# Splitting each product of the experts' down projection into two column halves of the TensorE array

## The chip, the cores and the metric

The kernel runs on 1 core of one Trainium2 chip. Its metric is the device time of one execution in microseconds (us). The kernel before takes 5473.53 us, the median of 3 runs (5473.13 to 5476.16 us).

## What is computed

One step of a hybrid backbone over 256 context tokens and 2048 latent tokens (2304 in all), model width 1024. A layer has a modulated RMSNorm, an input projection, two token mixers (a gated linear recurrence and a pooling mixer), a merge, and then a mixture of experts: each token goes to 4 of 32 experts. The change lies in the experts alone:

```python
gu = lax.ragged_dot(xs, w_gate_up, sizes) + b_gate_up[e_sorted]
gate = jnp.minimum(gu[:, :D_FF].astype(jnp.float32), SWIGLU_LIMIT)
up = jnp.clip(gu[:, D_FF:].astype(jnp.float32), -SWIGLU_LIMIT, SWIGLU_LIMIT)
act = ((up + 1.0) * gate * jax.nn.sigmoid(SWIGLU_ALPHA * gate)).astype(h.dtype)
out = lax.ragged_dot(act, w_down, sizes) + b_down[e_sorted]
```

`act` is a row of 1024 values per token and chosen expert, `w_down[e]` is 1024 x 1024. The last product is the down projection; its bias is added in a later stage.

## The kernel before

**Stages.** The program runs its stages one after the other: modulation, norm, input projection, recurrence (`stage_scan`), its output, pooling, merge, dispatch, experts (`stage_experts`), combine. Every engine has an instruction stream of its own, and semaphores tie the streams together.

**Blocks.** The dispatch sorts the (token, expert) pairs by expert into blocks of 128 rows; a block belongs to one expert. This input has 86 blocks. `experts` walks over the 32 experts and calls `step(B, e, nxt)` for each block B; `nxt` is the expert of the next block. Where `nxt` is another expert, the block is called a change of expert here; ScalarE (ACT) and VectorE (DVE) then also split the next expert's 12 weight chunks into a high and a low f16 part (`split`).

**Products.** Values are kept as f16 pairs, high and low. Each product of 128 x 128 by 128 x 512 is three matmuls: high by high, low by high, high by low. A matmul loads a stationary operand into the 128 x 128 array (the weight load) and streams a moving operand of 512 columns past it.

**One block on TensorE (PE)**, in the order written by hand in `step`:

- `up(B, e, 2)`, `act_T(B, 0)`, `up(B, e, 3)`: gate and up products of the second half of the hidden width. Each `up` begins with one bias matmul that contracts over 64 rows alone (L1953), then has 24 matmuls (L1955 to L1957). `act_T` is 8 transposes of the activation (L1965).
- `down(0, 0)`: 12 matmuls of the down projection into the first PSUM bank of `po` (L1972 to L1974). Stationary is `aT` (the activation, 128 contraction rows by 128 tokens), moving are 512 columns of `w2h` or `w2l`.
- `x_transposes(B + 1)`: 16 transposes of the next block's tokens (L1938).
- `down(0, 1)`: 12 matmuls into the second bank of `po`.
- `up(B + 1, nxt, 0)`, `act_T(B, 1)`, `up(B + 1, nxt, 1)`: the next block's first products. `up(.., 0)` waits for `xT_r`, the copy of the transposed tokens that ACT makes (`x_T`, L1838).
- `down(1, 0)`, `down(1, 1)`: 24 matmuls with the other half of the hidden width. After them ACT scales `po` into `out` (L1873) and GpSimd (POOL) adds it to the result in memory.

So the 48 down matmuls of a block stand in three runs: 12, 12 and 24. A run of 12 has transposes behind it, the other two have an `up`, which starts with the 64-row bias matmul.

**Other users of part of the array.** In `stage_scan` line 808 is a matmul of 32 stationary columns (a quarter of the array's columns) by 128 moving f32 columns; four heads go to the same quarter one after the other, then four for the other direction to another quarter. Line 795 is a matmul of 32 contraction rows. The trace holds two records for each of these f32 matmuls.

Of the kernel before, what the change touches and what calls it, by code (L numbers as in the profile page):

```python
# [1692 lines left out]
def stage_experts(nc, io, keep):  # L1693
# [7 lines left out]
    with ExitStack() as ctx:  # L1701
# [4 lines left out]
        w2h, w2l = sb("e_w2h", [P, KD, D], F16), sb("e_w2l", [P, KD, D], F16)  # L1706
# [6 lines left out]
        aT = sb("e_aT", [P, 2, 8, P], F16)  # L1713
# [3 lines left out]
        po = ctx.enter_context(nc.psum_tensor("e_po", [P, D], F32))  # L1717
# [16 lines left out]
        def experts(eng, step):  # L1734

            def one(e, nxt):
                first = eng.value_load(blocks[0:1, 0, bass.ds(e, 1)], min_val=0, max_val=MAX_BLOCKS - 1)
                last = eng.value_load(blocks[0:1, 1, bass.ds(e, 1)], min_val=0, max_val=MAX_BLOCKS - 1)
                with eng.If(first < last):
                    with eng.Fori(first, last) as B:  # L1740
                        step(B, e, e)
                step(last, e, nxt)

            with eng.Fori(0, E - 1) as e:
                one(e, e + 1)
            one(E - 1, None)
# [9 lines left out]
        with nc.Block() as blk:  # L1756

            @blk.sync
            def _(sp):
                sp.dma_start(idb[:], io["ident16"]).then_inc(consts, 16)  # L1760
                sp.dma_start(sel[:], io["expert_select"]).then_inc(consts, 16)
                for half in range(2):
                    sp.dma_start(bias[half * E:(half + 1) * E], io["b_gate_up"]).then_inc(consts, 16)

                def load(e, c):

                    sp.wait_ge(wl_ready, e * CHUNKS + c + 1)
                    if c < 8:
                        src = io["w_gate_up"][bass.ds(e * 8 + c, 1)].rearrange("o p n -> (o p) n")
                    else:  # L1770
                        src = io["w_down"][bass.ds(e * 4 + c - 8, 1)].rearrange("o p n -> (o p) n")
                    sp.dma_start(raw[:, c % RING], src).then_inc(raw_in[c % RING], 16)
                with sp.Fori(0, E) as e:
                    for c in range(CHUNKS):
                        load(e, c)
# [156 lines left out]
            @blk.tensor  # L1932
            def _(pe):
                def x_transposes(B):
                    pe.wait_ge(x_in, B * 16 + 16)
                    for p in range(2):
                        for k in range(KD):
                            mm = nc.tensor.transpose(px[p][:, bass.ts(k, P)], xraw[:, bass.ts(p * KD + k, P)], idb[:])  # L1938
                        mm.then_inc(tx[p], 1)

                def up(B, e, n):

                    p = n // 2
                    if n % 2 == 0:
                        pe.wait_ge(wl_ready, e * CHUNKS + 4 * p + 4 + RING)

                        pe.wait_ge(g1_used[p], B + 1)
                    if n == 0:
                        for q in range(2):
                            pe.wait_ge(xT_r[q], B + 1)  # L1950
                    pe.sem_inc(tick_pe, 1)
                    cols = bass.ds((n % 2) * F + p * 512, 512)
                    nc.tensor.matmul(pg[n][:], sel[:, bass.ds(e, 1)].to_broadcast([2 * E, P]), bias_hl[:, cols], start=True, stop=False)  # L1953
                    for k in range(KD):
                        nc.tensor.matmul(pg[n][:], xT[:, k], w1h[:, n, k], start=False, stop=False)  # L1955
                        nc.tensor.matmul(pg[n][:], xT[:, KD + k], w1h[:, n, k], start=False, stop=False)  # L1956
                        mm = nc.tensor.matmul(pg[n][:], xT[:, k], w1l[:, n, k], start=False, stop=(k == KD - 1))  # L1957
                    if n % 2:
                        mm.then_inc(g1[p], 1)

                def act_T(B, p):
                    pe.wait_ge(al_r[p], B + 1)
                    for q in range(2):
                        for k in range(4):
                            mm = nc.tensor.transpose(px[p][:, bass.ts(q * 4 + k, P)], ahl[:, p, q, bass.ts(k, P)], idb[:])  # L1965
                    mm.then_inc(ta[p], 1)

                def down(p, n):
                    cols = bass.ts(n, 512)
                    for k in range(4):  # L1970
                        wk = 4 * p + k
                        nc.tensor.matmul(po[:, cols], aT[:, p, k], w2h[:, wk, cols], start=(p == 0 and k == 0), stop=False)  # L1972
                        nc.tensor.matmul(po[:, cols], aT[:, p, 4 + k], w2h[:, wk, cols], start=False, stop=False)  # L1973
                        mm = nc.tensor.matmul(po[:, cols], aT[:, p, k], w2l[:, wk, cols], start=False, stop=(p == 1 and k == 3))  # L1974
                    return mm

                def step(B, e, nxt):
                    up(B, e, 2)
                    act_T(B, 0)
                    up(B, e, 3)  # L1980
                    pe.wait_ge(aT_r[0], B + 1)
                    pe.wait_ge(wl_ready, e * CHUNKS + 10 + RING)

                    pe.wait_ge(g2_used, B + 1)
                    down(0, 0)
                    if nxt is not None:
                        x_transposes(B + 1)
                    down(0, 1).then_inc(d0, 1)
                    if nxt is not None:
                        up(B + 1, nxt, 0)  # L1990
                    act_T(B, 1)
                    if nxt is not None:
                        up(B + 1, nxt, 1)
                    pe.wait_ge(aT_r[1], B + 1)
                    pe.wait_ge(wl_ready, e * CHUNKS + CHUNKS + RING)
                    down(1, 0)
                    down(1, 1).then_inc(g2, 1)

                for p in range(2):
                    pe.sem_inc(ta[p], 1)  # L2000
                    pe.sem_inc(g1_used[p], 1)
                pe.sem_inc(g2, 1)
                pe.sem_inc(g2_used, 1)
                pe.wait_ge(consts, 64)
                x_transposes(0)
                pe.wait_ge(bias_r, 1)
                up(0, 0, 0)
                up(0, 0, 1)
                experts(pe, step)
# [256 lines left out]
```

## Time and profile before

| | us |
|---|---|
| median of 3 runs | 5473.53 |
| the profiled execution: its own time | 5473.0 |
| its span, first to last instruction | 5471.3 |
| expert stage: first bias product, start of the last `out` | 2326.5, 5356.9 |
| mean granted TensorE clock over the span | 0.947 |

The profile is of one execution. In its tables PE is the matmul stream, PEld the weight loads, which run beside it. A matmul's recorded duration holds its latency through the array, so durations of neighbours overlap: the rate is read from the distance between starts. A granted clock of 1.00 is the 2.4 GHz level of TensorE, 0.50 the 1.2 GHz level.

### The profile page before, as it was taken

The numbers are of one execution on the slowest core, as the hardware profiler recorded it, in microseconds if no ns is written. First come the engines' busy times: TensorE is split into PE (matmuls) and PEld (weight loads), VectorE is DVE, ScalarE is ACT, GpSimd is POOL, SyncE is SP. The second block draws the span as 40 slices with busy tenths as digits, with TensorE's granted clock in tenths as the row PEclk, the third lists the DMA queues.
The fourth block names the chain that finished last, engine by engine and source line by source line (L and its number), as shares of the span: only waits on it lengthen the run. The fifth ranks groups of instructions, "written<-read, shape, count | busy, mean of one in ns | idle before, by whom it ended". The sixth has DMA issues, their size and how long they took to land. (4 is left out here: it accounts for less than half of the span.)

```text
span 5471.3 us, 74498 instructions
## 1 busy us (share of the span) xinstructions
PE 5022.9 (92%) x27587; PEld 2697.6 (49%) x27588; DVE 2484.5 (45%) x3331; ACT 1921.6 (35%) x2246; POOL 500.4 (9%) x672
## 2 busy tenths in 40 slices
PE   6899999978856999599999999999999999999996
PEld 5455554457745666244444444444444444444442
DVE  3110000069876555755433435553555535335436
ACT  3222222134421111144433434553455534335332
POOL 0000000012210000000111010011011110011101
PEclk8899999989956999799999999999999999999995
DMA  3221111132155432355433436553555536335426
GB/s 124 73 75 75 71 66 71 68 97 81 59 185 186 143 138 100 152 191 197 149 123 123 154 122 208 201 204 116 190 201 202 204 122 205 116 104 191 143 76 228
DMA packets 245256, 756.67 MB, mean 138 GB/s; under 512 B 36528, under 2 KB 121712, under 8 KB 190864
## 3 DMA queue, kind: packets, MB, share of 16 engines
q1 hardware_dynamic: 204304, 583.44, 29.4%
q0 software_dynamic: 38304, 163.07, 10.8%
q10 hardware_dynamic: 2592, 9.44, 0.4%
q8 instruction: 31, 0.51, 0.0%
q14 instruction: 25, 0.20, 0.0%
HBM read 615.35 MB, written 140.54 MB: 138 GB/s over the span
## 5 line engine op out<-in xcount | busy, mean ns | idle before, releaser
L1955 PE MATMUL e_pg<-e_w1h,e_xT 128*128 128x512 f16 x2752 | 1049.2, 381 | 0.0
L1956 PE MATMUL e_pg<-e_w1h,e_xT 128*128 128x512 f16 x2752 | 1045.1, 380 | 0.0
L1957 PE MATMUL e_pg<-e_w1l,e_xT 128*128 128x512 f16 x2752 | 1044.9, 380 | 0.0
L1891 DVE SCALAR_TENSOR_TENSOR e_w1l<-e_raw,e_w1h 128x2048 f16<-128x2048 f32 x256 | 574.8, 2288 | 288.2 <-ACT e_w1h L1820 288.2
L1897 DVE TENSOR_SCALAR e_gt<-e_pg 128x512 f32<-128x512 f32 x172 | 118.4, 688 | 1117.4 <-PE e_pg L1957 1117.4
L470 PE MATMUL p_acc<-hT_hi,p_wh 128*128 128x512 f16 (+1 forms) x1440 | 516.3, 359 | 12.7 <-DVE p_wl L433 12.7
L1972 PE MATMUL e_po<-e_w2h,e_aT 128*128 128x512 f16 x1376 | 521.5, 379 | 1.1 <-ACT e_aT L1834 1.1
L1974 PE MATMUL e_po<-e_w2l,e_aT 128*128 128x512 f16 x1376 | 521.5, 379 | 0.0
L1973 PE MATMUL e_po<-e_w2h,e_aT 128*128 128x512 f16 x1376 | 521.5, 379 | 0.0
L471 PE MATMUL p_acc<-hT_lo,p_wh 128*128 128x512 f16 (+1 forms) x1440 | 516.3, 359 | 0.0
L472 PE MATMUL p_acc<-hT_hi,p_wl 128*128 128x512 f16 (+1 forms) x1440 | 516.2, 358 | 0.0
L1820 ACT ACTIVATE e_w1h<-e_raw 128x2048 f16<-128x2048 f32 x256 | 475.0, 1908 | 1.6 <-DMA e_raw<-w_gate_up 1.6
L1955 PEld LDWEIGHTS e_pg<-e_w1h,e_xT 128*128 128x128 f16 x2752 | 268.9, 98 | 363.8 <-issue 80.6
L1957 PEld LDWEIGHTS e_pg<-e_w1l,e_xT 128*128 128x128 f16 x2752 | 269.8, 98 | 326.4 <-issue 2.7
L1956 PEld LDWEIGHTS e_pg<-e_w1h,e_xT 128*128 128x128 f16 x2752 | 270.0, 98 | 285.2 <-issue 1.9
L1824 ACT ACTIVATE e_sg<-e_gt 128x512 f32<-128x512 f32 x172 | 108.3, 630 | 783.5 <-DVE e_gt L1897 783.5
L1834 ACT COPY e_aT<-e_px 128x1024 f16<-128x1024 f16 x172 | 173.6, 1009 | 565.2 <-PE e_px L1965 565.2
L433 DVE SCALAR_TENSOR_TENSOR p_wl<-p_raw,p_wh 128x1024 f16<-128x1024 f32 x36 | 44.1, 1225 | 592.6 <-ACT p_wh L383 591.4
L1891 DVE SCALAR_TENSOR_TENSOR e_w2l<-e_raw,e_w2h 128x2048 f16<-128x2048 f32 x128 | 290.2, 2288 | 50.6 <-ACT e_w2h L1820 50.6
L1791 POOL DMA_INDIRECT ffn<-e_out,e_dcur x86 | 150.2, 1747 | 1710.5 <-ACT e_out L1873 1710.5
L406 ACT ACTIVATE p_ob<-p_acc 128x512 f32<-128x512 f32 (+1 forms) x140 | 77.6, 554 | 515.8 <-PE p_acc L472 515.7
L1820 ACT ACTIVATE e_w2h<-e_raw 128x2048 f16<-128x2048 f32 x128 | 240.2, 1900 | 2.3 <-DMA e_raw<-w_down 2.3
(295 smaller groups left out, 6796.8 us busy)
## 6 DMA issues: line engine op xcount, KB each, us to landing
e_raw<-w_gate_up SPq DMA_DIRECT2D x256, 1024.0 KB, 6.7
e_raw<-w_down SPq DMA_DIRECT2D x128, 1024.0 KB, 5.9
proj<-p_ob POOLq DMA_DIRECT2D x36, 1152.0 KB, 4.7
p_raw<-w_in SPq DMA_DIRECT2D x36, 512.0 KB, 4.0
g_sg<-proj SPq DMA_DIRECT2D x9, 2048.0 KB, 11.0
o_w<-w_ada SPq DMA_DIRECT2D x8, 2048.0 KB, 7.9
ffn<-d_clear SPq DMA_DIRECT2D x19, 512.0 KB, 5.2
n_x<-x SPq DMA_DIRECT2D x18, 512.0 KB, 3.7
```

The lines of the kernel that those rows point to most:

```text
L470: nc.tensor.matmul(acc[:, g, 0:n], wh[:, u, k], hi[:, k, t0:t0 + n], start=(k == 0), stop=False)
L471: nc.tensor.matmul(acc[:, g, 0:n], wh[:, u, k], lo[:, k, t0:t0 + n], start=False, stop=False)
L472: mm = nc.tensor.matmul(acc[:, g, 0:n], wl[:, u, k], hi[:, k, t0:t0 + n], start=False, stop=(k == KD - 1))
L1820: nc.scalar.mul(w_part(c, True), raw[:, c % RING], W_SCALE).then_inc(wh_ready, 1)
L1834: nc.scalar.copy(flatk(aT, p), px[p][:]).then_inc(aT_r[p], 1)
L1891: nc.vector.scalar_tensor_tensor(w_part(c, False), raw[:, c % RING], W_SCALE, w_part(c, True), ALU.mult, ALU.subtract).then_inc(wl_ready, 1)
L1955: nc.tensor.matmul(pg[n][:], xT[:, k], w1h[:, n, k], start=False, stop=False)
L1956: nc.tensor.matmul(pg[n][:], xT[:, KD + k], w1h[:, n, k], start=False, stop=False)
L1957: mm = nc.tensor.matmul(pg[n][:], xT[:, k], w1l[:, n, k], start=False, stop=(k == KD - 1))
L1972: nc.tensor.matmul(po[:, cols], aT[:, p, k], w2h[:, wk, cols], start=(p == 0 and k == 0), stop=False)
L1973: nc.tensor.matmul(po[:, cols], aT[:, p, 4 + k], w2h[:, wk, cols], start=False, stop=False)
L1974: mm = nc.tensor.matmul(po[:, cols], aT[:, p, k], w2l[:, wk, cols], start=False, stop=(p == 1 and k == 3))
```

## The change

In `down`, each of the three matmuls of a step k becomes two, one for tokens 0 to 63 and one for tokens 64 to 127. The stationary operand of each has 64 columns, which take one column half of the array, and each writes 64 partitions of the same PSUM bank. The moving operand is the same for both. Contraction rows, moving columns, start and stop flags and the semaphore increment behind the last matmul are as before.

```diff
                     for k in range(4):
                         wk = 4 * p + k
-                        nc.tensor.matmul(po[:, cols], aT[:, p, k], w2h[:, wk, cols], start=(p == 0 and k == 0), stop=False)
-                        nc.tensor.matmul(po[:, cols], aT[:, p, 4 + k], w2h[:, wk, cols], start=False, stop=False)
-                        mm = nc.tensor.matmul(po[:, cols], aT[:, p, k], w2l[:, wk, cols], start=False, stop=(p == 1 and k == 3))
+                        for at, w, first, last in ((k, w2h, p == 0 and k == 0, False), (4 + k, w2h, False, False),
+                                                   (k, w2l, False, p == 1 and k == 3)):
+                            for half in range(2):
+                                rows = slice(64 * half, 64 * half + 64)
+                                mm = nc.tensor.matmul(po[rows, cols], aT[:, p, at, rows], w[:, wk, cols], start=first, stop=last)
                     return mm
```

On PE, at the end of `down(0, 0)`, the 16 transposes of the next tokens and the start of `down(0, 1)`, the order before is (`e_po` is `po`, `e_px` takes the transposes):

```order
L1972 MATMUL e_po<-e_w2h,e_aT 128x512
L1973 MATMUL e_po<-e_w2h,e_aT 128x512
L1974 MATMUL e_po<-e_w2l,e_aT 128x512
L1935 ISA
L1938 MATMUL e_px<-e_idb,e_xraw 128x128 x16
L1972 MATMUL e_po<-e_w2h,e_aT 128x512
L1973 MATMUL e_po<-e_w2h,e_aT 128x512
L1974 MATMUL e_po<-e_w2l,e_aT 128x512
```

and in the change, at the same place:

```order
L1976 MATMUL e_po<-e_w2h,e_aT 64x512 x4
L1976 MATMUL e_po<-e_w2l,e_aT 64x512 x2
L1935 ISA
L1938 MATMUL e_px<-e_idb,e_xraw 128x128 x16
L1976 MATMUL e_po<-e_w2h,e_aT 64x512 x4
L1976 MATMUL e_po<-e_w2l,e_aT 64x512 x2
```

Each matmul of 128 output rows stands as two of 64 rows, the halves taking turns; the transposes stay between the runs, at the full size. On PE, at the end of `up(.., 1)` and the start of `down(1, 0)`, the change has:

```order
L1955 MATMUL e_pg<-e_w1h,e_xT 128x512
L1956 MATMUL e_pg<-e_w1h,e_xT 128x512
L1957 MATMUL e_pg<-e_w1l,e_xT 128x512
L1997 REGISTER_ALU
L1976 MATMUL e_po<-e_w2h,e_aT 64x512 x4
L1976 MATMUL e_po<-e_w2l,e_aT 64x512 x2
```

A full matmul now stands directly ahead of a half one; nothing else moved on any engine.

## Rows read from the trace of the kernel before

**Rows 1.** Busy time by engine, expert stage: us, busy (instructions), granted clock.

```profile
core 0: us, PE busy (x) PEld busy (x) DVE busy (x) ACT busy (x) POOL busy (x), PEclk, DMA share, GB/s
2488.00:5356.00 2868.00, 2828.22 (x14713) 1315.14 (x14712) 1336.19 (x1172) 1235.67 (x1087) 281.30 (x326) 1.00 0.47 157
```

**Rows 2.** Waits of PE, 2340 to 5360 us: total us, times, longest us.

```profile
PE e_pg L1953 <- ACT e_xT L1838: 45.8, 31, 5.8
PE e_px L1965 <- DVE e_ahl L1906: 2.8, 1, 2.8
PE e_po L1972 <- ACT e_aT L1834: 1.1, 1, 1.1
```

**Rows 3.** Timeline of PE, down(1, 0) and down(1, 1): start us, us.

```profile
3503.67 0.38 PE L1972 MATMUL e_po<-e_w2h,e_aT 128*128 128x512 f16 x1
...
3508.63 0.38 PE L1974 MATMUL e_po<-e_w2l,e_aT 128*128 128x512 f16 x1
3508.95 0.39 PE L1953 MATMUL e_pg<-e_bias_hl,e_sel 64*128 64x512 f16 x1
3509.26 0.39 PE L1955 MATMUL e_pg<-e_w1h,e_xT 128*128 128x512 f16 x1
3509.49 0.38 PE L1956 MATMUL e_pg<-e_w1h,e_xT 128*128 128x512 f16 x1
```

**Rows 4.** The instructions on tile e_po: duration ns min/median/max, first and last start.

```profile
L1972 PEld LDWEIGHTS e_po<-e_w2h,e_aT x1376: 95/98/98, 2355.9 to 5355.8; 128*128 128x128 f16 x197
L1972 PE MATMUL e_po<-e_w2h,e_aT x1376: 379/379/389, 2356.1 to 5356.0; 128*128 128x512 f16 x197
L1873 ACT ACTIVATE e_out<-e_po,wts x86: 1093/1113/1114, 2379.3 to 5356.9; 128x1024 f32<-128x1024 f32 x86
```

**Rows 5.** The 32-column matmuls of the recurrence, tile s_op, line 808: duration ns.

```profile
L808 PEld LDWEIGHTS s_op<-s_S,s_qh x1152: 106/110/111, 1149.0 to 1489.6; 128*32 128x32 f32 x192
L808 PE MATMUL s_op<-s_S,s_qh x1152: 272/273/298, 1149.0 to 1489.7; 128*32 128x128 f32 x192
```

**Rows 6.** Timeline of PE in the recurrence, around line 808.

```profile
1307.37 0.38 PE L795 MATMUL s_up<-s_v,s_khT 32*128 32x128 f32 x2
1307.68 0.30 PE L808 MATMUL s_op<-s_S,s_qh 128*32 128x128 f32 x1
...
1307.68 0.52 PE L808 MATMUL s_op<-s_S,s_qh 128*32 128x128 f32 x3
...
1313.90 2.46 PE L808 MATMUL s_op<-s_S,s_qh 128*32 128x128 f32 x32
```

**Rows 7.** Line 808 alone, slices of 0.11 us: matmul records that touch each.

```profile
1307.91:1308.02 0.11, 0.11 (x3) 0.11 (x2) 1.00 0.00 0
1308.35:1308.46 0.11, 0.11 (x6) 0.11 (x4) 1.00 0.00 0
```

**Rows 8.** Timeline of PE in the recurrence, matmuls of two row groups taking turns.

```profile
1306.26 0.27 PE L795 MATMUL s_up<-s_v,s_khT 32*128 32x128 f32 x1
1306.26 0.27 PE L795 MATMUL s_trp<-s_v,s_khT 32*128 32x128 f32 x1
1306.37 0.27 PE L795 MATMUL s_up<-s_v,s_khT 32*128 32x128 f32 x1
1306.37 0.27 PE L795 MATMUL s_trp<-s_v,s_khT 32*128 32x128 f32 x1
```

**Rows 9.** The 32-row matmuls of line 795: duration ns min/median/max.

```profile
L795 PE MATMUL s_trp<-s_v,s_khT x576: 270/270/372, 1146.3 to 1484.2; 32*128 32x128 f32 x192
```

**Rows 10.** Timeline of one block at a change of expert: DVE, PE and ACT.

```profile
3025.54 4.49 DVE L1891 SCALAR_TENSOR_TENSOR e_w1l<-e_raw,e_w1h 128x2048 f16<-128x2048 f32 x2 [1.38 <-ACT e_w1h L1820]
3029.95 0.69 DVE L1897 TENSOR_SCALAR e_gt<-e_pg 128x512 f32<-128x512 f32 x1
...
3027.88 0.38 PE L1957 MATMUL e_pg<-e_w1l,e_xT 128*128 128x512 f16 x1
...
3033.34 1.92 ACT L1838 COPY e_xT<-e_px 128x1024 f16<-128x1024 f16 x2
...
3035.69 0.39 PE L1953 MATMUL e_pg<-e_bias_hl,e_sel 64*128 64x512 f16 x1 [1.37 <-ACT e_xT L1838]
```

**Rows 11.** Busy time by engine during the recurrence, columns as in rows 1.

```profile
1149.00:1490.00 341.00, 302.96 (x2987) 269.40 (x2986) 306.25 (x811) 147.80 (x304) 75.15 (x68) 0.99 0.24 73
```

## The prediction
> **What bounds the kernel now.** I read three views. First the busy times by engine in the expert stage [rows 1]: PE is busy for 2828 of 2868 us at a granted clock of 1.00, the 2.4 GHz level; DVE, ACT and POOL are busy for half of it or less. So in this stage PE sets the time, and a busy PE with overlapping records still has to be asked for its rate. That is in the timeline [rows 3]: the first and the last of the 24 matmuls of `down(1, 0)` and `down(1, 1)` start 4.96 us apart, 23 steps of 0.2157 us. A matmul with its weight load costs 0.2157 us of PE, although its record lasts 0.379 us [rows 4], and the load's own record of 0.098 us [rows 4] adds nothing to the step: it lies beside the matmul before it. Third, the waits of PE [rows 2]: one kind matters, 31 waits of `up(.., 0)` for ACT's copy of the transposed tokens, 45.8 us in all, the longest 5.8 us, so about 1.33 us for each of the other 30. The rest of the stage is a dense stream. What the change does to PE's stream is therefore paid in full, except where one of those 31 waits stands behind it.
>
> **What the change removes and adds.** It removes 48 matmuls of 128 columns in each of the 86 blocks [rows 4], 4128 in all, and adds 8256 of 64 columns, with as many weight loads. Each half still streams 512 moving columns, so each still needs about 0.2157 us of its column half. The whole question is whether the two halves run at the same time, and what it costs to go from the whole array to halves and back.
>
> **Do two column groups run at once?** The recurrence shows it, with quarters. Where matmuls of one quarter stand alone, a slice of 0.11 us is touched by 3 records, each about 0.273 us long; where a second quarter is at work too, by 6 [rows 5, 7]. A single quarter steps by about 0.11 us: three matmuls take 0.52 us from the first start to the last end [rows 6], and without the last one's own 0.273 us and the first one's extra 0.025 us (298 less 273 ns) [rows 5] two steps are left, 0.22 us. At that step 32 of them would need 31 x 0.11 + 0.27 + 0.025 = 3.7 us; they took 2.46 us [rows 6], since the hand-written order gives each quarter eight records in a row and only part of them meet. Two row groups that take turns one by one, as the halves do in the change, start in pairs: two at 1306.26 and two at 1306.37 us, 0.11 us a pair, the step of one [rows 8]. A quarter reads 128 f32 columns, 512 bytes per partition, in 0.11 us, and a half will read 512 f16 columns, 1024 bytes, in 0.2157 us: the same rate of two moving streams has been borne. So I take **no extra time per pair** in the steady part of a run. The ends: nothing, and 0.01 us a pair, the rounding of [rows 8]; below nothing is excluded, because a half still streams 512 columns at the clock it already has [rows 1]. The Trainium skill ("TensorE: Matmul & The Clock Gate", section "Measured speedup vs the span model") puts each further tile of a pack about 4 ns behind the one before; if every pair paid that, the sum below would be 16.5 us higher by it. The pairs of [rows 8] repeat at one step, so I don't add it.
>
> **The way in and out of halves.** No row shows a whole-array matmul followed by a 64-column one. The nearest are matmuls on part of the array's rows or columns:
>
> - From the whole array to the 64-row bias matmul the step is 3508.95 - 3508.63 = 0.32 us instead of 0.216, and from there back 0.31, then 0.23 us [rows 3]: 0.10 us to go in, 0.10 us to come out and 0.01 us behind it for the load that no longer lies beside a matmul.
> - From 32 rows to 32 columns in the recurrence: two records starting at 1307.37 last 0.38 us together, so the second starts at 1307.48; line 808 starts at 1307.68 [rows 6]. That is 0.20 us instead of 0.11, so 0.09 us.
> - The first load of such a run stands exposed: line 808's longest record is 298 against 273 ns [rows 5], 25 ns for 32 columns; line 795's 372 against 270 ns [rows 9], 102 ns for 128 columns. For 64 columns both give 0.05 us in proportion. The two halves lie in different columns, so I take their loads as simultaneous.
>
> So an entry costs 0.10 + 0.05 = **0.15 us** (ends 0.09 + 0.025 = 0.115 and, loads one after the other, 0.10 + 0.10 = 0.20), and an exit to whole-array matmuls 0.10 + 0.01 = **0.11 us** (ends 0.09 and, with the second half 0.05 us behind, 0.16). A block has three runs, so three entries. `down(0, 0)` ends in transposes of the whole array: one exit, new in 85 blocks. The other two runs end in the 64-row bias matmul, which already pays 0.10 us today, so their exits are costed at nothing; the cover is the switch that stands there in [rows 3], and if leaving halves cost 0.05 us more than leaving the whole array, 172 exits would add 8.6 us. Sum: 86 x 3 x 0.15 + 85 x 0.11 = 38.7 + 9.4 = 48.1 us.
>
> **What the waits give back.** At a change of expert [rows 10], DVE works on two weight splits from 3025.54, and starts on PE's finished product at 3029.95 only, though PE's last matmul of it started at 3027.88; ACT's copies come at 3033.34 behind that, and PE starts the next `up` at 3035.69 after waiting 1.37 us. This chain hangs on the splits, not on `down(0, 0)` and `down(0, 1)`, which PE runs meanwhile. So what the change adds in these two runs (two entries and an exit, 0.15 + 0.11 + 0.15 = 0.41 us) comes out of the wait in 31 blocks: 31 x 0.41 = 12.7 us. The rest of the wait, about 0.9 us, stays. No work on another engine grows; ACT's read of `po` is signalled by the last half, and the later stages are as before.
>
> **Sum.** 48.1 - 12.7 = 35.4 us on the profiled execution's own 5473.0 us (its span is 5471.3, with 1.7 us around it): **5508 us**. The median of the runs is 0.5 us from that execution, so no correction. By the low ends: 86 x 3 x 0.115 + 85 x 0.09 - 31 x 0.32 = 27 us, 5500 us. By the high ends: 86 x 3 x 0.20 + 85 x 0.16 - 31 x 0.56 = 48 us, and 0.01 us for each of the 4128 pairs, 41 us less 7 us in the 31 waits: 5555 us. The forecast's own range is 5500 to 5555.
>
> **Rivals.**
>
> - *No drain between the whole array and halves (not slower).* At both switches that the rows show, into the bias matmul and into line 808, the number of contraction rows changes [rows 3, 6]. If PE need only empty when the row groups change, a half, which keeps all 128 rows, follows at once, its load hides beside the matmul before, and entries and exits cost 0. It decides at the step from the last `up` matmul to the first half: 0.216 us instead of about 0.32. Time: 5473 us. Against it: all switches seen cost 0.09 to 0.10 us whatever they switch. Chance 0.08.
> - *The halves run one after the other.* In the recurrence the two quarters write different PSUM tensors; the halves write the same bank. If one bank takes one stream, 4128 more steps of 0.2157 us are 890 us, all 45.8 us of waits less, 48 us of entries: about 5473 + 890 + 48 - 45 = 6366 us. For it: no row has two column groups in one bank. Against it: the halves write different partitions, and the streams overlap elsewhere [rows 6, 7]. Chance 0.09.
> - *Loads of halves are exposed in every pair.* If a half's load can't lie beside the other half's matmul, every pair pays 0.05 us (both at once) to 0.10 us: 206 to 413 us, plus 48 and less 41 us of waits: 5686 to 5893 us. Against it: line 808 steps by 0.11 us with a load for each, where an exposed one costs 25 ns more [rows 5, 6], and the loads of today hide within the same rows [rows 3, 4]. The Trainium skill speaks for this one ("TensorE: Matmul & The Clock Gate", section "The mechanism"): a weight load overlaps matmuls in flight only where its row group differs, and both halves use all rows. The trace disagrees for a single quarter; for alternating halves no run here shows it yet. Chance 0.07.
>
> **Numbers.** The forecast has 0.76. A measurement of this kernel can tell about 0.2%, 11 us, from no change. Within 11 us lies the no-drain case: same 0.08. Nothing in the rows makes the kernel over 11 us faster; 0.02 is left for what they don't show. Slower: 0.90. The range takes the forecast's own range and the no-drain case, with 5 us above it for a dearer switch, and leaves out the two dear rivals: 5470 to 5560.
>
> **What would show it right or wrong.** Right: halves start in pairs a few ns apart, the pairs 0.216 us apart; the first half of a run starts about 0.31 us after the last whole matmul; the transposes start about 0.1 us late; the 30 waits shrink from 1.33 to about 0.9 us; the granted clock stays 1.00. Pairs 0.43 us apart would mean halves in turn, 0.27 to 0.32 us exposed loads, 0.22 us from whole to half no drain. A clock below 1.00 in the stage would make the sum wrong altogether; the recurrence held 0.99 with its quarters [rows 11].

## The result and the profile after

The changed kernel takes 5508.38 us, the median of 3 runs (5506.48 to 5509.54), against 5473.53 before: a ratio of 1.0061 with a 95% interval of 1.0043 to 1.0079, 34.9 us slower. The forecast was 5508 us. The median fell on it, but not all terms of the sum did: one was too large and others were missing, and these errors cancel.

The profiled execution took 5509.54 us, with a span of 5507.9 us against 5471.3. First the busy times in the expert stage (columns as in [rows 1]):

```profile
2488.00:5390.00 2902.00, 2869.82 (x18660) 1355.93 (x18660) 1339.86 (x1173) 1242.25 (x1089) 292.93 (x326) 1.00 0.47 155
```

PE still bounds the stage at a granted clock of 1.00. Its waits, against the first row of [rows 2]:

```profile
PE e_pg L1953 <- ACT e_xT L1838: 34.4, 31, 5.2
PE e_px L1965 <- DVE e_ahl L1906: 3.9, 1, 3.9
```

The waits for the copied tokens are the same 31 and 11.4 us shorter in all. The instructions on `e_po`, against [rows 4]:

```profile
L1976 PEld LDWEIGHTS e_po<-e_w2h,e_aT x5504: 106/110/111, 2359.9 to 5393.5; 128*64 128x64 f16 x197
L1976 PE MATMUL e_po<-e_w2h,e_aT x5504: 378/379/404, 2359.9 to 5393.7; 128*64 128x512 f16 x197
L1976 PE MATMUL e_po<-e_w2l,e_aT x2752: 378/379/380, 2360.4 to 5394.0; 128*64 128x512 f16 x197
```

There are 8256 halves instead of 4128 whole matmuls, each half of the same 379 ns, and the longest 404: 25 ns for an exposed load of 64 columns. The timeline of PE at a change of expert and then through one block, to be laid beside [rows 3]:

```profile
2992.45 0.38 PE L1976 MATMUL e_po<-e_w2l,e_aT 128*64 128x512 f16 x2
2992.93 0.38 PE L1953 MATMUL e_pg<-e_bias_hl,e_sel 64*128 64x512 f16 x1
...
3537.04 0.38 PE L1957 MATMUL e_pg<-e_w1l,e_xT 128*128 128x512 f16 x1
3537.35 0.62 PE L1976 MATMUL e_po<-e_w2h,e_aT 128*64 128x512 f16 x4
3537.80 0.38 PE L1976 MATMUL e_po<-e_w2l,e_aT 128*64 128x512 f16 x2
3538.02 0.38 PE L1976 MATMUL e_po<-e_w2h,e_aT 128*64 128x512 f16 x2
...
3539.32 0.60 PE L1976 MATMUL e_po<-e_w2h,e_aT 128*64 128x512 f16 x4
3539.75 0.38 PE L1976 MATMUL e_po<-e_w2l,e_aT 128*64 128x512 f16 x2
3540.06 1.07 PE L1938 MATMUL e_px<-e_idb,e_xraw 128*128 128x128 f16 x16
3541.06 0.62 PE L1976 MATMUL e_po<-e_w2h,e_aT 128*64 128x512 f16 x4
...
3543.46 0.38 PE L1976 MATMUL e_po<-e_w2l,e_aT 128*64 128x512 f16 x2
3543.77 0.39 PE L1953 MATMUL e_pg<-e_bias_hl,e_sel 64*128 64x512 f16 x1
```

A row of x2 is one pair: two halves in 0.38 us, the record of one. Pairs follow at 3537.80 and 3538.02, 0.22 us apart. The first half stands 0.31 us behind the last whole matmul (3537.04 to 3537.35), the transposes 0.31 us behind the last pair (3539.75 to 3540.06) and the bias matmul 0.31 us behind it (3543.46 to 3543.77), as in [rows 3]. A first row of four halves lasts 0.62 us and a later one 0.60: the load that lies bare. And at 2992.93 a bias matmul starts 0.48 us behind the last pair (2992.45), where a change of expert follows.

Where the time went, from the distances between all starts on PE in the stage, before and after (median distance in ns, sum over all in us):

```
step                                      count   before  after   more, us
whole up -> first half                      171     216     309    +16.0
transpose -> first half                      85      56     149     +7.9
first pair -> second pair of a run          257     216     237     +5.4
other steps from pair to pair, second halves                        +1.7
last pair -> transposes                      86     216     312     +8.2
first -> second transpose behind them        86      56      66     +0.9
waits for xT before up(.., 0)                31                    -11.4
last pair -> bias at a change of expert      30     312     475     +4.9
first wait for ahl                            1                     +1.1
```

The last block has no next tokens to transpose, so its first two runs are one: 257 runs in all. The terms make 34.7 us; the stage, from its first to its last matmul, grew by 34.2 us (3043.7 to 3078.0). The other 2.4 us of the span lie in stages that the change doesn't touch: the first matmul of the expert stage started at 2312.7 us before and at 2316.0 after, and between 2309.9 and 2320.1 us in the traces of the experiments, so nothing shows this part to be the change's. Nor is the first wait for `ahl` shown to be: it is 2.8 us before, 3.9 after and 1.9 to 4.1 in the experiments.

### The profile page after: what moved, and what is told of

Its sections match the earlier page's. It is cut to its first block and busy times, and to the rows that moved or that the text cites. A ratio compares the mean times of both kernels' runs of the same rounds, so it can differ in the third digit from the quotient of the medians.

```text
span 5507.9 us, 82754 instructions
## 1 busy us (share of the span) xinstructions
PE 5065.4 (92%) x31715; PEld 2741.0 (50%) x31716; DVE 2485.3 (45%) x3331; ACT 1924.9 (35%) x2246; POOL 512.7 (9%) x672
## 5 line engine op out<-in xcount | busy, mean ns | idle before, releaser
L1976 PE MATMUL e_po<-e_w2h,e_aT 128*64 128x512 f16 x5504 | 829.3, 381 | 1.1 <-ACT e_aT L1834 1.1
L1976 PE MATMUL e_po<-e_w2l,e_aT 128*64 128x512 f16 x2752 | 526.1, 379 | 0.0
L1976 PEld LDWEIGHTS e_po<-e_w2h,e_aT 128*64 128x64 f16 x5504 | 289.8, 110 | 312.0 <-issue 46.6
```

Of the source, the lines that this page charges most:

```text
L1976: mm = nc.tensor.matmul(po[rows, cols], aT[:, p, at, rows], w[:, wk, cols], start=first, stop=last)
```

## The experiments

**The theory** after the first comparison: the price is that of going between the whole array and a part of it; pairs cost nothing; at a change of expert something else is added. **Rivals:** a price for each pair; a price of leaving halves that hides elsewhere. The first four kernels ran beside the kernel before on one chip (its median there 5474.11 us, 14 runs), the last four on another occasion (5475.55 us, 13 runs).

**One pair in a run** keeps the ways in and out and takes nearly all pairs away.

```diff
-                            for half in range(2):
-                                rows = slice(64 * half, 64 * half + 64)
+                            halves = 2 if k == 0 and at == k and w is w2h and (p, n) != (1, 1) else 1
+                            for half in range(halves):
+                                rows = slice(P // halves * half, P // halves * (half + 1))
```

> Only the first product of down(0,0), of down(0,1) and of down(1,0) is two halves; the other 45 products of a block are whole, so a block has 3 pairs instead of 48, but 3 ways in and 3 ways out. Theory (the price is that of going between the whole array and halves): each way in 0.118 us (0.093 for the step and 0.025 for the exposed load, as measured in the changed kernel), each way out 0.106; 86 x 3 x 0.224 = 57.8 us, of which the 31 waits for xT give back 31 x 0.448 = 13.9: about 44 us over the kernel before, 5517 us, more than the changed kernel's 5508. The steps at a change of expert from the last down matmul to the bias matmul stay 0.312 us, as the last 12 products are whole. Rival (the 35 us are a price of each pair of halves, 8.5 ns): 3 pairs of 48 cost 2 us, 5476 us.

Measured: 5519.06 us, ratio 1.0079 (1.0062 to 1.0096). Three pairs in a block cost 45 us, more than the 34.9 us of the change with its 48 pairs, so it is not the pairs. The timeline at one such pair:

```profile
3004.23 0.38 PE L1957 MATMUL e_pg<-e_w1l,e_xT 128*128 128x512 f16 x1
3004.54 0.73 PE L1977 MATMUL e_po<-e_w2h,e_aT 128*64 128x512 f16 x3
3005.11 0.38 PE L1977 MATMUL e_po<-e_w2l,e_aT 128*128 128x512 f16 x1
```

The pair stands 0.31 us behind the whole matmul, and the pair and one whole matmul (x3) take 0.57 us to the next start where two whole ones take 0.43. The steps to the bias matmul at changes of expert were 0.31 us, all of them.

**Halves in one half of the hidden width alone.** In the two kernels `halves` is 2 where p is 0, or where p is 1.

```diff
-                            for half in range(2):
-                                rows = slice(64 * half, 64 * half + 64)
+                            halves = 2 if p == 0 else 1
+                            for half in range(halves):
+                                rows = slice(P // halves * half, P // halves * (half + 1))
```

> Halves in down(0,0) and down(0,1) alone; down(1,0) and down(1,1) whole as before. Theory (price per way in and out, and PE's sequencer short of a lead only where halves stand directly ahead of a change of expert): 2 ways in and 1 out, 86 x (0.236 + 0.106) = 29.4 us, less 31 x 0.342 = 10.6 from the waits for xT: about 19 us over before, 5492 us; the step from the last down matmul to the next bias matmul is 0.31 us at every change of expert. Rival (leaving halves is dearer at a change of expert for a reason that lies in the halves): the steps of 0.47 us would move to the other exit or stay.

> Halves in down(1,0) and down(1,1) alone; down(0,0) and down(0,1) whole as before. Theory: 1 way in, 86 x 0.118 = 10.1 us, and at the 30 changes of expert a step of 0.47 instead of 0.31 us between the last half and the bias matmul, 5 us: about 15 us over before, 5489 us; the waits for xT stay at 45.8 us, as nothing is added ahead of them. Rival (a price per pair): half of 35 us, 17.5, with steps in the pairs longer than 0.216 us, and with p0_only alike.

Measured: 5493.83 us with p 0, ratio 1.0038 (1.0023 to 1.0052), and 5488.81 us with p 1, 1.0026 (1.0016 to 1.0036). Between them the times don't tell the theory from a price per pair; the steps do. With p 0 alone the wait row is

```profile
PE e_pg L1953 <- ACT e_xT L1838: 34.9, 31, 5.5
```

and all 30 changes of expert step by 0.31 us; with p 1 alone it is

```profile
PE e_pg L1953 <- ACT e_xT L1838: 45.3, 31, 5.5
```

that is, nothing given back, and the 30 steps are 0.42 to 0.58 us. So what is given back belongs to `down(0, ..)`, and the long steps to halves directly ahead of a change of expert.

**Transposes first**: the same number of pairs, two runs in a block instead of three.

```diff
-                    down(0, 0)
                     if nxt is not None:
                         x_transposes(B + 1)
+                    down(0, 0)
                     down(0, 1).then_inc(d0, 1)
```

> All products halves as in the change, but the transposes of the next block's tokens stand ahead of down(0,0) instead of between down(0,0) and down(0,1): 2 runs of 24 pairs in a block instead of 3 runs, one way in and one way out less. Theory: 86 x 2 x 0.118 = 20.3 us for two ways in, 5 us at the changes of expert, less 31 x 0.118 = 3.7 from the waits: about 22 us over before, 5495 us, 13 us under the changed kernel. Rival (a price per pair): 5508 us, as the number of pairs is the same.

Measured: 5495.17 us, 1.0039 (1.0025 to 1.0053). One way in and one way out less took 13 us off the changed kernel's time, with every pair still there. The kernel before with its transposes moved alike was not run, but the steps tell the cause: the transposes now follow an `up` at 0.216 us, whole behind whole, and both ways in and the steps at changes of expert (0.47 us) are as in the change. Of the waits 4.3 us were given back:

```profile
PE e_pg L1953 <- ACT e_xT L1838: 41.5, 31, 5.4
```

**The bias matmul over 128 rows**: the kernel before, whole products, and the one instruction of the expert stage that uses part of the array made whole. The added partitions are zeros.

```diff
-        bias, bias_hl, sel = sb("e_bias", [2 * E, 2 * F]), sb("e_bias_hl", [2 * E, 2 * F], F16), sb("e_sel", [2 * E, E], F16)
+        bias, bias_hl, sel = sb("e_bias", [2 * E, 2 * F]), sb("e_bias_hl", [P, 2 * F], F16), sb("e_sel", [P, E], F16)
...
+                nc.vector.memset(sel[2 * E:], 0.0)
+                nc.vector.memset(bias_hl[2 * E:], 0.0)
...
-                    nc.tensor.matmul(pg[n][:], sel[:, bass.ds(e, 1)].to_broadcast([2 * E, P]), bias_hl[:, cols], start=True, stop=False)
+                    nc.tensor.matmul(pg[n][:], sel[:, bass.ds(e, 1)].to_broadcast([P, P]), bias_hl[:, cols], start=True, stop=False)
```

> Products of the down projection whole, as before; the bias matmul contracts over 128 rows instead of 64 (the operands' other 64 partitions are zeros), so it no longer uses part of the array. Theory (0.09 to 0.10 us is the price of any step between the whole array and a part of it): per bias matmul 0.096 in, 0.103 out and 0.010 behind it fall away, 344 x 0.209 = 71.9 us; at 31 waits for xT about 0.305 us each come back as longer waits, 9.5 us: about 62 us faster than before, 5411 us. Rival (the long steps around the bias matmul come from its broadcast stationary operand or from the waits that stand there): no change, 5474 us.

Measured: 5411.66 us, ratio 0.9884 (0.9867 to 0.9900): faster than both kernels. The steps around the bias matmul, to be laid beside [rows 3]:

```profile
2828.94 0.38 PE L1976 MATMUL e_po<-e_w2l,e_aT 128*128 128x512 f16 x1
2829.16 0.38 PE L1955 MATMUL e_pg<-e_bias_hl,e_sel 128*128 128x512 f16 x1
2829.37 0.38 PE L1957 MATMUL e_pg<-e_w1h,e_xT 128*128 128x512 f16 x1
2829.59 0.38 PE L1958 MATMUL e_pg<-e_w1h,e_xT 128*128 128x512 f16 x1
```

All 0.21 or 0.22 us, where 0.32, 0.31 and 0.23 stood. The longer contraction adds nothing to the step, the broadcast operand neither, and part of the gain comes back as a longer wait:

```profile
PE e_pg L1955 <- ACT e_xT L1838: 52.2, 31, 6.2
```

**Halves and the 128-row bias matmul** takes the cover from the ways out into the bias matmul. Its edit is that of the change and that of the kernel above.

> The change with the 128-row bias matmul: the cover of the ways out of halves into the bias matmul is gone. Theory: on top of the 128-row kernel's 5411 us the halves cost 30.4 us for the ways in, 9.0 for the way out into the transposes, now also 0.106 us for each way out into a whole bias matmul that no wait hides (54 + 55, 11.5 us), 7.6 us at the changes of expert, less 10.6 from the waits: 48 us, 5459 us. Rival (leaving halves costs only where a part-array instruction or transposes follow, so nothing here): 37 us, 5448 us, and the steps from the last half to the bias matmul are 0.22 us.

Measured: 5462.77 us, 51 us over the 128-row kernel (5411.66); its ratio to the kernel before is 0.9975 (0.9965 to 0.9985). Where neither a wait nor a change of expert stands behind it, the step from the last pair to the now whole bias matmul is 0.312 us, not 0.22:

```profile
2844.16 0.38 PE L1978 MATMUL e_po<-e_w2l,e_aT 128*64 128x512 f16 x2
2844.48 0.39 PE L1955 MATMUL e_pg<-e_bias_hl,e_sel 128*128 128x512 f16 x1
2844.70 0.38 PE L1957 MATMUL e_pg<-e_w1h,e_xT 128*128 128x512 f16 x1
```

So the way out is paid there too, and in the change it was hidden only because a 64-row matmul paid it already.

**Quarters**: the same products in four quarters, four instructions where the change has two.

```diff
-                            for half in range(2):
-                                rows = slice(64 * half, 64 * half + 64)
+                            for half in range(4):
+                                rows = slice(32 * half, 32 * half + 32)
```

> Each product as four of 32 tokens in the four column quarters, taking turns. Theory: four streams run at once, 0.216 us for four; ways in and out as with halves, except that the first load is exposed for 12 ns if its time goes by bytes (25 ns for 64 f16 columns and for 32 f32 columns), and for 25 ns or less if by anything else; the last down matmul of a block is reached with about the same number of instructions queued, which is half the time: at a change of expert the cover falls from 2.14 to about 1.1 us, and the step to the bias matmul grows from 0.47 to about 1.5 us. In sum 29 + 9 + 36 - 11 = 63 us over before, 5537 us. Rival (the 0.47 us at a change of expert are a price of leaving parts of the array): the step stays 0.47 us, 5510 us. Rival (only two streams at once): about 890 us more, 6400 us.

Measured: 5531.19 us, 1.0101 (1.0081 to 1.0121). Four streams do run at once:

```profile
3008.24 0.61 PE L1976 MATMUL e_po<-e_w2h,e_aT 128*32 128x512 f16 x8
3008.68 0.39 PE L1976 MATMUL e_po<-e_w2l,e_aT 128*32 128x512 f16 x4
3008.89 0.60 PE L1976 MATMUL e_po<-e_w2h,e_aT 128*32 128x512 f16 x8
```

Eight quarters and the next four start 0.44 us apart, two steps of 0.216 us. The instructions on `e_po`:

```profile
L1976 PEld LDWEIGHTS e_po<-e_w2h,e_aT x11008: 92/97/97, 2359.5 to 5417.0; 128*32 128x32 f16 x197
L1976 PE MATMUL e_po<-e_w2h,e_aT x11008: 379/379/390, 2359.5 to 5417.2; 128*32 128x512 f16 x197
```

A first load of 32 f16 columns lies bare for 11 ns (390 less 379). And the waits of PE have a new row:

```profile
PE e_pg L1953 <- ACT e_xT L1838: 34.2, 31, 4.3
PE e_pg L1953 <- issue: 28.9, 31, 1.0
```

At the changes of expert the array now stands idle for about 0.9 us before the bias matmul, with no wait that the profile shows ("issue"); the step there is 1.33 us, where 1.5 was expected.

**In turn**: the halves one after the other, twelve by twelve.

```diff
-                    for k in range(4):
...
-                            for half in range(2):
-                                rows = slice(64 * half, 64 * half + 64)
+                    for half in range(2):
+                        rows = slice(64 * half, 64 * half + 64)
+                        for k in range(4):
...
```

> All products halves, but not taking turns: the 12 of the first half, then the 12 of the second, in each call of down. Theory (PE looks only some instructions ahead, as line 808 of the recurrence shows, where the next group of eight starts when four of the last are left): each group starts about 3.5 steps of 0.216 us before the last ends; a block takes 8.5 + 8.5 + 13.5 steps more, 6.6 us, 566 us for 86 blocks, about 6040 us. Rival (halves overlap in any order): 5508 us. Rival (they overlap only as neighbours): 890 us over before, 6360 us.

Measured: 5997.82 us, one run. The timeline of three groups of one run, and of a last half ahead of a change of expert:

```profile
3000.51 0.62 PE L1976 MATMUL e_po<-e_w2h,e_aT 128*64 128x512 f16 x2
...
3002.26 0.38 PE L1976 MATMUL e_po<-e_w2l,e_aT 128*64 128x512 f16 x1
3002.27 0.81 PE L1976 MATMUL e_po<-e_w2h,e_aT 128*64 128x512 f16 x4
...
3004.03 0.81 PE L1976 MATMUL e_po<-e_w2h,e_aT 128*64 128x512 f16 x4
...
3090.63 0.38 PE L1976 MATMUL e_po<-e_w2l,e_aT 128*64 128x512 f16 x1
3090.94 0.39 PE L1953 MATMUL e_pg<-e_bias_hl,e_sel 64*128 64x512 f16 x1
```

Groups of twelve start 1.76 us apart, 8 steps and 0.03 us: the next (3002.27) begins just behind the ninth of the last (3002.26), and the two share four steps, where I had expected 3.5. A record does not name its half; that from there on two rows of steps of 0.216 us run side by side tells them apart. Over the stage the steps within the down projection grew by 538 us, while the waits for xT shrank from 45.8 to 1.0 us; my expectation had left out those waits and the ways in and out (33 us). Taking turns one by one is what keeps the pairs at the time of whole matmuls, and the overlap reaches only a few instructions ahead.

**What a change of expert adds.** There PE leaves one loop and enters the next: it branches (line 1744), loads the next expert's two block numbers (lines 1737, 1738), compares and branches again, while the array works off what was issued before. The trace has those instructions as records too. From the first of them, over the changes of expert of each kernel (medians, us):

```
kernel            last down matmul starts   own instructions end   last down -> bias
before                     3.65                    2.54                 0.31
one pair in a run          3.65                    2.55                 0.31
in turn                    2.82                    2.56                 0.31
the change                 2.14                    2.56                 0.475
quarters                   1.28                    2.55                 1.33
```

The control takes the same 2.5 to 2.6 us everywhere. Where the queued matmuls and the step of 0.31 us behind them last longer than that, it is covered; where they don't, the bias matmul starts 2.61 us after the branch, 0.06 us behind the last of PE's own instructions, whatever the array does (2.14 + 0.475 = 2.61, 1.28 + 1.33 = 2.61). At the branch 17 matmul records are still to come before, 20 in the change and 24 with quarters, but two or four of them run at once, so the same queue covers less time. *In turn* leaves halves there as the change does, and pays 0.31 us: leaving halves is not the reason. The 31st change of expert leaves the loop over the experts, and its control takes about 2.0 us: in the change its step is 0.31 us, all covered, and with quarters 0.79 us (2.01 + 0.06 - 1.28 = 0.79).

## Why the prediction was right, and where it was not

- **Pairs cost nothing: right.** Second halves start 2 to 5 ns behind the first, pairs follow at 0.216 us. The Trainium skill ("TensorE: Matmul & The Clock Gate", section "Measured speedup vs the span model") has about 4 ns for a further tile; the offset is that, and it isn't paid by every pair, as the 16.5 us by it would have needed: all other steps among pairs make 1.7 us.
- **A way in, 0.15 us: mechanism right, size off.** The step is 0.093 us longer (predicted 0.10), the bare load 0.021 to 0.025 us and not 0.05. The term *86 x 3 x 0.15* = 38.7 us measured 29.3 (16.0 + 7.9 + 5.4). The step that failed is the proportion "for 64 columns both give 0.05 us": both rows were f32, and a load of 64 f16 columns lies bare no longer than one of 32 f32 columns.
- **The way out into the transposes, 0.11 us: right.** 8.2 + 0.9 = 9.1 us, predicted 9.4.
- **The ways out into the bias matmul, costed at nothing: right for the reason given at 109 of them (54 behind `down(0, 1)` with no wait, 55 behind `down(1, 1)`), which step by 0.312 us before and after, and wrong at the 30 changes of expert behind `down(1, 1)`,** where 4.9 us came in; the other 31 end in the waits for xT. The prediction named the switch as the only cover and priced its loss by a dearer exit (8.6 us over 172 of them; the trace has 170). The cover that was lost is another one: the time that the queued matmuls give PE's own instruction stream. No row read for the prediction warned of it, as a cover that suffices leaves no idle time. The trace of the kernel before does hold the margin: PE's own instructions end 2.54 us after the branch, and the bias matmul starts at 3.96. At two records per step, the 20 records still queued in the change last only about ten steps of 0.2157 us, 2.16 us.
- **What the waits give back, 12.7 us: right,** 11.4 us, with the smaller way in.
- **The sum** came out at 5508 because the ways in were priced 9.4 us too high, most of it the load, while 4.9 us at the changes of expert, 1.7 among the pairs, 1.1 in the first wait and 2.4 outside the stage (these two not shown to be the change's) were missing and the waits gave back 1.3 us less. These errors have different causes and cancel by chance; that the median fell on the forecast to the microsecond is luck, and the terms show how good the mechanism was.
- **Rivals.** *No drain* fell: the step from a whole matmul to a half is 0.31 us with all contraction rows kept, and 0.31 the other way. *One after the other* fell: two halves, and four quarters, write one bank at once. *Exposed loads* fell: two loads a pair, and steps of 0.216 us. One sentence of the Trainium skill spoke for it ("TensorE: Matmul & The Clock Gate", section "The mechanism"): loads overlap matmuls in flight only where the row group differs. This trace shows otherwise, since both halves use all rows and their loads are hidden (pairs at 0.216 us); the measurement decides.

Why a step between the whole array and a part costs 0.09 to 0.10 us is not settled here. That it is paid per step, in both directions, for fewer rows as for fewer columns, is shown by the steps of 0.31 us into and out of halves, quarters and the 64-row bias matmul; what PE does in it is not.

## What to carry to other kernels

Here two column halves that take turns ran at the rate of one whole matmul, so splitting a product that already fills the array gained nothing and paid about 0.11 us for each way in and as much for each way out that nothing hid: count the changes between the whole array and parts of it, not the instructions. The same count finds gains: one bias matmul over 64 rows at the head of each `up` cost 1.2% of this kernel, and padding it with zeros to 128 rows gave that back. Instructions that run side by side emptied PE's queue in less time, so look at what the queue has to cover, here the loop's own branches and loads, before making them smaller.

## What the runs showed that I had not expected

- The four bare loads seen of part of the array follow bytes per partition better than columns: 11 ns for 32 f16 columns (64 bytes), 25 for 64 f16 columns and for 32 f32 columns (128 bytes), 102 for 128 f32 columns (512 bytes) [rows 5, 9]. A load of 128 f16 columns for the whole array (256 bytes) lies bare for about 10 ns behind the bias matmul, as long as one quarter's, so it does not follow the same line.
- The control between two loops on PE takes 2.55 us, and a queue whose last matmul starts 2.14 us after the branch leaves 0.16 us of it bare at each of 30 places.
- A later matmul for a free column half overtakes: in *in turn*, with twelve for the busy half ahead of it, it starts just behind the ninth, while three of them still wait.
